# Five chain products of an RWKV-7 time mixing on all four 64x64 quarters of TensorE

### Which function is being tuned?

```python
def rwkv7_scan(r, decay, k, v, kk, a):
    def step(state, inp):
        r_t, w_t, k_t, v_t, kk_t, a_t = inp
        sa = jnp.einsum("bhvk,bhk->bhv", state, -kk_t)
        state = (state * w_t[:, :, None, :]
                 + sa[..., None] * (kk_t * a_t)[:, :, None, :]
                 + v_t[..., None] * k_t[:, :, None, :])
        y = jnp.einsum("bhvk,bhk->bhv", state, r_t)
        return state, y
...
def first_block(x, mem, ...):
    proj = rms_norm(h, norm_mix_w[l]) @ w_in[l]
    y_rwkv = rwkv7_group(p_rwkv, ...)
    y_diff = diff_attn_group(p_diff, ...)
    h = h + jnp.concatenate([y_rwkv, y_diff], axis=-1) @ w_out[l]
    h = h + memory_cross_attn(...)
    hn = rms_norm(h, norm_mlp_w[l])
    h = h + jnp.square(jax.nn.relu(hn @ w_up[l])) @ w_down[l]
```

### What does the change do?

P2, PT2, P4, PT4 and TT2 are done on all four quarters. P2 and PT2 read their blocks by chunk half and write them by head half (head 0 on partitions 0 to 63); P4, PT4 and TT2 read these by head half and write by chunk half again. Each of them now fills half of two PSUM banks instead of one whole bank. TT2's moving operand must lie by head too, so one product is added for each pair of heads: PTH, P times the identity, on all four quarters, to which VectorE adds the identity as it takes it out of PSUM. PTH stands in TT2's old place in the order, and TT2 moves behind PT4; VectorE's addition of TT2 moves behind P8's issue. The list grows by two entries, so the skew between pairs grows by one. All reads of PSUM get a two-part form.

```diff
-    p.AKT d.RBT p.RKT d.AKT p.P2 d.RKT p.PT2 a.P2 p.X a.PT2 p.TT2 a.X p.P4 d.TT2 p.PT4 a.P4 p.TT3 a.PT4 p.P8 d.TT3 a.P8 p.TT4
+    p.AKT d.RBT p.RKT d.AKT p.P2 d.RKT p.PT2 a.P2 p.X a.PT2 p.PTH a.X p.P4 d.PTH p.PT4 a.P4 p.TT2 a.PT4 p.P8 d.TT2 p.TT3 a.P8 d.TT3 p.TT4
...
-RW_QUAD = ("L", "RBT", "AKT", "RKT", "MT", "RT", "N", "Y")
+RW_QUAD = ("L", "RBT", "AKT", "RKT", "MT", "RT", "N", "Y", "P2", "PT2", "PTH", "P4", "PT4", "TT2")
...
+            to_heads = dict(P2=("PT", "P"), PT2=("P", "PT"), PTH=("P", "I"))
+            to_chunks = dict(P4=("PT2", "P2"), PT4=("P2", "PT2"), TT2=("P2", "PTH"))
...
-                         X=["d.AKT", "a.tV"], TT2=["a.P2", "d.RBT"], P4=["a.PT2"], TT3=["a.P4", "d.TT2"], P8=["a.PT4", "a.P4"],
+                         X=["d.AKT", "a.tV"], TT2=["a.P2", "d.PTH"], P4=["a.PT2"], TT3=["a.P4", "d.TT2"], P8=["a.PT4", "a.P4"],
...
-                elif st in mats:
+                elif st in to_heads or st in to_chunks:
+                    for cp in range(4):
+                        for turn in range(2):
+                            for cpar in range(2):
+                                hh, at_ = cpar ^ turn, (hp, cpar ^ turn, cp, cpar)
+                                if st in to_chunks:
+                                    a_, b_ = (by_row(n, *at_) for n in to_chunks[st])
+                                    last = mm(quad(st, hp, hh, cpar, cp), a_, b_, start=True, stop=True)
+                                else:
+                                    a_, b_ = (by_chunk(n, *at_) for n in to_heads[st])
+                                    last = mm(quad(st, hp, cpar, hh, cp), a_, b_, start=True, stop=True)
+                elif st in in_chunks:
...
+                elif op == "PTH":
+                    mm_done("X", hp)
+                    go(TTO(by_head(s_("PTH")), rw_pair(op, hp), mask2("eye64"), ALU.add))
                 elif op in ("TT2", "TT3", "TT4", "TT5", "TT6"):
-                    go(TTO(s_("TT"), b_[:], s_("TT"), ALU.add))
+                    go(TTO(two(s_("TT")), b_, two(s_("TT")), ALU.add))
```

More of the change, by code:

```diff
@@ L532, in program @@
         SLOT = dict(P=0, Bd=1, B=2, Kd=3, PT=4, O32=5, O64=6, RBT=7, AKT=8, RKT=9, A=10,
-                    P2=1, PT2=3, TT=2, P4=0, PT4=4, P8=1, T=3, Z=4, W=0, G=1, MT=5, N=6, RT=8, X=10, S=3, Y=4,
+                    P2=1, PT2=3, TT=2, PTH=8, P4=0, PT4=4, P8=1, T=3, Z=4, W=0, G=1, MT=5, N=6, RT=8, X=10, S=3, Y=4,
                     cs=5, sw=6, ex=0, inc=4, neg=7, dec=8, a=9, kk=10, t=1, d=2, dsq=5, rs=7)
@@ L561, in tmv @@
                 return tm[hp % 2][i][64 * cpar:64 * cpar + 64, cp, 64 * hh:64 * hh + 64]
-            mats = dict(X=("AKT", "V"), P2=("PT", "P"), PT2=("P", "PT"), PT4=("P2", "PT2"), TT2=("P2", "TT"), P4=("PT2", "P2"), TT3=("P4", "TT"),
-                        P8=("PT4", "P4"), TT4=("P8", "TT"), Z=("O32", "TT"), TT5=("T", "Z"), Z2=("O64", "TT"),
-                        TT6=("T", "Z"), W=("TT", "Atm"), G=("TT", "X"))
+            to_heads = dict(P2=("PT", "P"), PT2=("P", "PT"), PTH=("P", "I"))
+            to_chunks = dict(P4=("PT2", "P2"), PT4=("P2", "PT2"), TT2=("P2", "PTH"))
+            in_chunks = dict(TT3=("P4", "TT"), P8=("PT4", "P4"), TT4=("P8", "TT"), Z=("O32", "TT"), TT5=("T", "Z"), Z2=("O64", "TT"), X=("AKT", "V"),
+                             TT6=("T", "Z"), W=("TT", "A"), G=("TT", "X"))
             feats = dict(L=("A", "B"), RBT=("B", "R"), AKT=("K", "A"), RKT=("K", "R"))
-            tms = dict(Atm=0, Bdtm=1, Kdtm=2, V=3)
             after = dict(zw=[], za=[], dn=[], kk2=["a.sq"], bonus=["d.rk"], tV=[], tA=["d.A"], L=["d.B"],
-                         tBd=["d.Bd"], tKd=["d.Bd"], RBT=["d.Bd"], AKT=["d.Bd"], RKT=["d.Bd"], P2=["d.PT"], PT2=["d.PT"], PT4=["a.PT2", "a.P2"],
-                         X=["d.AKT", "a.tV"], TT2=["a.P2", "d.RBT"], P4=["a.PT2"], TT3=["a.P4", "d.TT2"], P8=["a.PT4", "a.P4"],
+                         tBd=["d.Bd"], tKd=["d.Bd"], RBT=["d.Bd"], AKT=["d.Bd"], RKT=["d.Bd"], P2=["d.PT"], PT2=["d.PT"], PTH=["d.PT"], PT4=["a.PT2", "a.P2"],
+                         X=["d.AKT", "a.tV"], TT2=["a.P2", "d.PTH"], P4=["a.PT2"], TT3=["a.P4", "d.TT2"], P8=["a.PT4", "a.P4"],
                          TT4=["a.P8", "d.TT3"], Z=["d.TT4"], TT5=["a.Z", "d.T4"], Z2=["d.TT5"], TT6=["a.Z2", "d.T5"],
@@ L579, in rwkv_pe, with by_chunk, by_row @@
             sem_of = dict(a="rw_act", d="rw_dve")
-            def operand(name, hp, hh, cp, cpar):
-                if name in tms:
-                    return tmv(tms[name], hp, hh, cp, cpar)
+            def by_chunk(name, hp, hh, cp, cpar):
+                if name == "I":
+                    return C("eye64", slice(64 * cpar, 64 * cpar + 64))
+                if name in ("V", "A"):
+                    return tmv(3 if name == "V" else 0, hp, hh, cp, cpar)
                 return blk(sl(name, hp), hh, cp, cpar)
+            def by_row(name, hp, hh, cp, cpar):
+                return sl(name, hp)[64 * hh:64 * hh + 64, (4 * cpar + cp) * 64:(4 * cpar + cp) * 64 + 64]
             halves = [0]
@@ L603, in rwkv_pe @@
                     continue
-                bank = rw_bank(st, hp)
+                bank = RB[RW_BANKS[(st, hp)][0]]
                 for x in RW_BANKS_AFTER[(st, hp)]:
@@ L644, in rwkv_pe @@
                             for cpar in range(2):
-                                a_, b_ = (operand(n, hp, hh, cp, cpar) for n in mats[st])
+                                a_, b_ = (by_chunk(n, hp, hh, cp, cpar) for n in in_chunks[st])
                                 last = mm(blk(bank, hh, cp, cpar), a_, b_, start=True, stop=True)
@@ L682, in rwkv_pe, with rw_half, rw_wide, two @@
                 out_of_psum(*RW_BANKS_LAST[b])
-        def rw_bank(st, hp):
-            return RB[RW_BANKS[(st, hp)][0]]
+        def rw_half(st, hp, i):
+            return RB[RW_BANKS[(st, hp)][i]][:, 0:256]
+        def rw_wide(st, hp):
+            b = RW_BANKS[(st, hp)][0]
+            if st not in RW_QUAD:
+                return two(RB[b])
+            t = Xall[:, b:b + 2] if b < 4 else Mall[:, b - 4:b - 2]
+            return t[:, :, 0:256]
+        def two(ap):
+            return ap.rearrange("p (b n) -> p b n", b=2)
         def rw_pair(st, hp):
-            b = RW_BANKS[(st, hp)][0]
-            t = Xall[:, b:b + 2, 0:256] if b < 4 else Mall[:, b - 4:b - 2, 0:256]
-            return t.rearrange("p b (c t) -> p b c t", t=64)
+            return rw_wide(st, hp).rearrange("p b (c t) -> p b c t", t=64)
         def quad(st, hp, bank, part, cp):
-            return RB[RW_BANKS[(st, hp)][bank]][64 * part:64 * part + 64, 64 * cp:64 * cp + 64]
+            return rw_half(st, hp, bank)[64 * part:64 * part + 64, 64 * cp:64 * cp + 64]
         def by_head(ap):
@@ L723, in rwkv_act @@
                     act.wait_ge(S["da_y"], 3)
-                    nc.scalar.activation(da_rs[:], rw_bank(op, hp), ACT.Ln, scale=1.0 / P, bias=C("eps5")).then_inc(S["da_ln"], 1)
+                    nc.scalar.activation(two(da_rs[:]), rw_wide(op, hp), ACT.Ln, scale=1.0 / P, bias=C("eps5")).then_inc(S["da_ln"], 1)
                     act.wait_ge(S["da_ln"], 4)
@@ L735, in rwkv_act @@
                     mm_done(op, hp)
-                    go(sl("sw", hp)[:], rw_bank(op, hp)[:], ACT.Sigmoid, bias=V("w_decay0", hp))
+                    go(two(sl("sw", hp)[:]), rw_wide(op, hp), ACT.Sigmoid, bias=V("w_decay0", hp))
                 elif op == "za":
                     mm_done(op, hp)
-                    go(sl("a", hp)[:], rw_bank(op, hp)[:], ACT.Sigmoid, bias=V("a0", hp))
+                    go(two(sl("a", hp)[:]), rw_wide(op, hp), ACT.Sigmoid, bias=V("a0", hp))
                     if hp == 3:
@@ L769, in rwkv_act @@
                     mm_done(op, hp)
-                    go(tm[hp % 2][("tA", "tBd", "tKd", "tV").index(op)][:].rearrange("p c f -> p (c f)"),
-                       rw_bank(op, hp)[:], ACT.Copy)
+                    go(two(tm[hp % 2][("tA", "tBd", "tKd", "tV").index(op)][:].rearrange("p c f -> p (c f)")),
+                       rw_wide(op, hp), ACT.Copy)
                 elif op == "N":
                     mm_done(op, hp)
-                    nc.scalar.activation(sl("S", hp)[:, 64:128], rw_bank(op, hp)[:, 0:64], ACT.Copy)
+                    nc.scalar.activation(sl("S", hp)[:, 64:128], rw_half(op, hp, 0)[:, 0:64], ACT.Copy)
                     go(by_parity(sl("N", hp)[:]), rw_pair(op, hp), ACT.Copy)
@@ L780, in rwkv_act @@
                     mm_done(op, hp)
-                    go(sl("rs", hp)[:], rw_bank(op, hp)[:], ACT.Ln, scale=1.0 / 64, bias=C("epsgn"))
+                    go(two(sl("rs", hp)[:]), rw_wide(op, hp), ACT.Ln, scale=1.0 / 64, bias=C("epsgn"))
                 elif op == "grs":
@@ L786, in rwkv_act @@
                     mm_done(op, hp)
-                    go(sl("Z" if op == "Z2" else op, hp)[:], rw_bank(op, hp)[:], ACT.Copy)
+                    go(two(sl("Z" if op == "Z2" else op, hp)[:]), rw_wide(op, hp), ACT.Copy)
         def rwkv_dve(dve, lo, fill_out):
@@ L810, in mask2 @@
```

(12 more changed lines are left out.)

### What does the profiler show before the change?

The page is one execution under the profiler, slowest core; times in us unless marked ns, Lnnn a source line. Parts: engine busy times, 40 slices in busy tenths (PEclk is TensorE's granted clock), DMA queues, the critical chain, the costliest instruction groups (busy, mean ns, idle before and its releaser), DMA issues.

```text
span 1989.9 us, 33005 instructions
## 1 busy us (share of the span) xinstructions
PE 1944.7 (98%) x14082; PEld 1661.4 (83%) x14082; DVE 1334.0 (67%) x1751; ACT 838.3 (42%) x1257; POOL 118.8 (6%) x126
## 2 busy tenths in 40 slices
PE   8999899999999999999999999999999999999998
PEld 6877777778788988987989889889886678889897
DVE  5476667565578776758545687767666658777765
ACT  4233634244345443445324444434444644434432
POOL 1155000000000000001000000000002200000000
PEclk9999999999999999999999999999999999999999
DMA  8212214025513332324221223323332112333331
GB/s 264 86 64 80 94 34 137 15 95 100 113 47 102 107 106 86 106 77 137 85 88 40 64 85 107 106 85 106 106 122 85 48 43 85 106 96 99 102 104 45
DMA packets 138641, 182.12 MB, mean 92 GB/s; under 512 B 4853, under 2 KB 103365, under 8 KB 138112
## 3 DMA queue, kind: packets, MB, share of 16 engines
q1 hardware_dynamic: 135392, 168.91, 26.3%
q0 software_dynamic: 3104, 11.11, 2.7%
HBM read 172.66 MB, written 7.34 MB: 90 GB/s over the span
## 4 chain that ended last, share of the span: by engine, by line
PE 92%; DVE 5%; ACT 2%; issue 1%; DMA 1%; SPq 0%; DVEq 0%; ACTq 0%
PE X L1521 20%; PE M L1433 18%; PE M L1434 18%; PE M L1435 18%; PE X L646 2%; PE M L1494 1%; PE M L1495 1%; PE M L1496 1%; PE M L646 1%; PE M L1845 1%; PE X L1833 1%; DVE w_lo L2305 1%; PE X L1822 1%; PE X L1433 1%; PE X L1435 1%
## 5 line engine op out<-in xcount | busy, mean ns | idle before, releaser
L1434 PE MATMUL M<-u,raw_lo 128*128 128x512 f32 x728 | 287.9, 396 | 0.0
L1433 PE MATMUL M<-u,w_hi 128*128 128x512 f32 x728 | 287.9, 395 | 0.0
L1435 PE MATMUL M<-u,w_hi 128*128 128x512 f32 x728 | 286.1, 393 | 0.0
L1929 ACT ACTIVATE w_hi<-raw 128x2048 fp32r<-128x2048 f32 x113 | 215.5, 1907 | 89.7 <-PE M L1496 43.5
L1984 ACT ACTIVATE us<-X 128x256 f32<-128x256 f32 x156 | 60.2, 386 | 427.2 <-PE X L1521 427.2
L2455 DVE TENSOR_TENSOR h<-h,M 128x512 f32<-128x512 f32 x184 | 123.6, 684 | 145.0 <-PE M L1435 144.9
L1521 PE MATMUL X<-t,w_hi 128*128 128x256 f32 x936 | 173.2, 282 | 0.0
L1435 PEld LDWEIGHTS M<-u,w_hi 128*128 128x128 f32 x728 | 137.7, 189 | 32.8
L1433 PEld LDWEIGHTS M<-u,w_hi 128*128 128x128 f32 x728 | 136.8, 188 | 30.8
L1434 PEld LDWEIGHTS M<-u,raw_lo 128*128 128x128 f32 x728 | 136.7, 188 | 29.8
L2305 DVE TENSOR_TENSOR w_lo<-raw,w_hi 128x2048 fp32r<-128x2048 f32 x56 | 128.1, 2287 | 35.5 <-ACT w_hi L1929 35.5
(11 more groups left out here) (549 smaller groups left out, 4586.3 us busy)
## 6 DMA issues: line engine op xcount, KB each, us to landing
raw<-in_w_up_dram SPq DMA_DIRECT2D x48, 1024.0 KB, 5.4
raw<-in_w_down_dram SPq DMA_DIRECT2D x48, 1024.0 KB, 5.1
raw<-in_w_in_dram SPq DMA_DIRECT2D x12, 1024.0 KB, 8.2
raw<-in_a_w_in_dram SPq DMA_DIRECT2D x12, 1024.0 KB, 5.4
h<-in_x_dram SPq DMA_DIRECT2D x16, 256.0 KB, 8.1
raw<-in_w_mk_dram SPq DMA_DIRECT2D x4, 1024.0 KB, 5.1
raw<-in_w_mv_dram SPq DMA_DIRECT2D x4, 1024.0 KB, 5.4
raw<-in_w_out_dram SPq DMA_DIRECT2D x4, 1024.0 KB, 7.1
```

What stands on the lines that cost most here:

```text
L1433: mm(dst, wh, xh, start=start, stop=False)
L1434: mm(dst, wl, xh, start=False, stop=False)
L1435: return mm(dst, wh, xl, start=False, stop=stop)
L1929: nc.scalar.activation(hi_of(n)[:, :, :], raw[:, n % 4], ACT.Copy).then_inc(S["w_hi_ready"], 1)
```

### How long did it take before?

| what | value |
|---|---|
| median of 3 runs | 1989.49 us (1988.53 to 1989.57) |
| the profiled execution's own time | 1991.69 us |
| its span | 1989.9 us |
| TensorE (PE) busy | 1944.7 us, 98% of the span |
| VectorE (DVE) busy | 1334.0 us, 67% |
| ScalarE (ACT) busy | 838.3 us, 42% |
| share of PE in the chain that ended last | 92% (DVE 5%, ACT 2%) |
| line 646 (the chain products) in that chain | 2% into X, 1% into M |

### What happened to the run time?

| kernel | median | runs |
|---|---|---|
| before | 1989.29 us | 6, from 1988.12 to 1989.72 |
| changed | 1996.59 us | 6, from 1993.41 to 1997.66 |

The account below looks back on a forecast made before the run. TensorE was taken to bound the program, with chain products sometimes waiting on ScalarE's copies and VectorE's additions. Gains of 0.2 to 0.4 us in each of three pairs and 0.3 to 1.1 in the first, about 1.5 together, gave 1988.2 us (1984.8 to 1991.8).

Parts of the forecast that it names:

- The work that the change saves: Chain products in time mixing: 0.935 us on two quarters, 0.52 on four; 6.2 us less over four pairs, the most possible.
- The estimate for the first pair: First pair of heads, with no earlier pair's output ahead: a gain of 0.3 to 1.1 us.
- The same order holds: Last three pairs: the second pair's order of waits applies to each, leaving a gain of 0.2 to 0.4 us each.
- VectorE's fixed sequence: Second pair: PTH's addition follows the first pair's output, then TT2 and a second 0.68 us addition; waiting takes the products' savings.
- the second bank of each product: First pair: two banks a product make more products wait for a copy; counted within its 0.3 to 1.1 us gain.
- The clock as the way to a slower end: Last three pairs: idle stretches of about 2 us lower TensorE's clock, about 1.7 us each, ending at 1993 us; slower 0.09.

### Why was the prediction wrong?

**The cause.** The change takes about 6 us of work off TensorE and adds 11 us of waits (13.9 us before, 24.9 us after, in the stage). The main cause is the longer list. It has two entries more, while the skew between the pairs grew by one, so one half of each pair comes one place later against the next pair; and it makes two additions by VectorE out of one. With the products left on two quarters, this list alone costs 12.8 us. The four quarters, which take 10 us of work off that kernel (six products of four pairs, 0.42 us each), give back only a part of them, 5.5 us by the medians: in three pairs two of the products now wait for a PSUM bank, 6.0 us in all, and only some of that is made good by waits that go elsewhere. By the ratio to the kernel before:

| products | pairs meet as before | one place later |
|---|---|---|
| old, one bank | 1 | 1.0043 |
| old, two banks reserved | 0.9998 | not run |
| new list with PTH, on two quarters | 1.0035 | 1.0065 |
| new list with PTH, on four quarters | 1.0032 and 1.0029 | 1.003, the change |

Each interval reaches 0.0009 to 0.0013 to either side. In time, the one place costs the old products 8.2 us (1997.90 against 1989.68 us). The whole list change without four quarters costs 12.8 us (2003.58 against 1990.74 us), 3.7 us of it the work of the added product. Four quarters then give back 5.5 us of that by the medians, down to 7.3 us (1996.59 against 1989.29 us), 7.0 us by the ratios and 7.7 us between the two profiles.

**The work that the change saves: right.** A product was put at 0.935 us on two quarters and 0.52 us on four, together 6.2 us less over four pairs. Measured starts on four quarters lie 0.51 us apart, and TensorE's busy time fell by 6.6 us, some of which may come from one stretch less at the lower clock. The estimate for the first pair, which has no previous pair's output ahead of it, was a gain of 0.3 to 1.1 us; its first state step came 0.86 us earlier.

**"The same order holds": wrong, and the step that failed.** The prediction took the order around the chain for unchanged and left a gain of 0.2 to 0.4 us in each of the last three pairs; a cost of the order stood in its sum at nothing. But the list grew by two entries and the skew by one, and one place with the old products alone costs 8.2 us. (The sum has a slip besides: 1.5 us off 1989.49 us is 1988.0, not 1988.2 us. It changes nothing.) TensorE's idle time, summed from the trace over stops of more than 0.15 us, for the stretches in which the chain runs from the squares P2 and PT2 to Z, and for the rest of the stage:

| kernel | chain | rest |
|---|---|---|
| before | 1.9 us | 9.2 us |
| old products, two banks reserved | 4.5 us | 7.7 us |
| old products, one place later | 5.2 us | 12.4 us |
| the change on two quarters | 6.9 us | 13.5 us |
| the change on two quarters, pairs as before | 3.1 us | 11.9 us |
| the change | 11.1 us | 11.0 us |
| the change, pairs as before | 11.0 us | 9.0 us |

The shift alone adds 3.3 us of waits in the chain and 3.2 us outside it, with the old products. At the same order, going from two quarters to four adds 4.2 us of waits in the chain and takes 2.5 us off the rest.

**VectorE's fixed sequence and the banks: the right mechanisms, mis-sized.** The prediction said that PTH's addition would stand behind the previous pair's gate step, with TT2 and a second addition behind it, and that this would take most of the gain. So it went: in the second pair the gate step's operation ended at 288.35 us, PTH's addition at 288.95 us, and TT2 followed. More than that work stood behind it. PT4 shared a bank with the gate step (1.23 us of waiting in each of three pairs), X took the bank of the variance (0.78 us in each of three), and TT3 was now TT4's neighbour, so that its addition lay open (0.88 us in each of four pairs; none before in the second). The prediction did name the second bank of each product as a source of waits, but reckoned it in for the first pair alone, where those two do not come. A run without two operations of VectorE's sequence had no wait ahead of PT4 in the second pair, which shows what held it; its time, 1995.23 us with a wide spread, shows no clear gain.

The Trainium skill, "TensorEngine Tiling (Array Packing)", "PSUM Bottleneck", says that tiling speeds up TensorE but not the copies out of PSUM, which may become the limit after a fourfold speedup. The trace agrees already at 1.8 times: here a product took 0.51 us and a copy 0.60 us.

The Trainium skill, the same page, "Gotcha 1: PSUM Pressure", says that different row tiles write to different banks, and each product on four quarters takes two here. That this presses on the allocation is seen with two banks reserved for the old products: PT2 waited 1.27 us for a copy in each of three pairs, though the time did not show it (ratio 0.9998). With the products on four quarters and the old alignment the same wait of 1.27 us comes in three pairs.

**The clock as the way to a slower end: not the cause.** The prediction gave 1993 us if new idle stretches lowered TensorE's clock. The profiled execution of the changed kernel had one stretch at 1.2 GHz in the stage (mean clock 0.72 in a window of 6 us), the one before had two (0.76 over 7 us and 0.72 over 6 us). The loss is there without it. Nor did the six runs of the changed kernel have a low clock: 0.996 to 0.998 over the whole execution, where thirteen runs of the kernel before, on one chip, had 0.994 to 0.999.

**What stays open.** Giving the pairs of the changed kernel their old alignment took 2 us of idle time off the rest of the stage, yet the ratio stayed (1.0032 and 1.0029), and the chain waited as long as before (11.0 us). There PT2 and PT4 waited for banks, 1.27 and 0.85 us in each of three pairs, and TensorE stopped for 2.88 us in one profile and 3.00 us in the other, in the middle of PT4 of the third pair, while the DMA engines were full; from then to 344 us it ran at 1.2 GHz. So restoring the one place does not undo the loss; the place costs 8.2 us with the old products, and what it costs with the new ones is not shown. With the products on two quarters the stop was 0.97 us at the old alignment and 1.22 us one place later, in the change as given 0.39 us (in PT2), in the kernel before 0.15 us (in P8). The clock takes a part there too: both profiles have 0.994 over the whole execution, that of the kernel before 0.996. That TensorE then lacked its next instructions, which it takes faster on four quarters and which come by DMA as well (the profile's page has a queue of instructions with 1.85 MB), was only argued. How much of the loss of the change as given belongs to the place and how much to the second addition cannot be split further: one after the other they cost 8.2 and 7.8 us, together 12.8 us. The profiles account for 4.9 of the 7.3 us between the medians.

### What carries over to other kernels?

Where engines work down fixed lists, an added entry is a change to the order of everything behind it: put the merged orders of before and after side by side for every engine, and look at what now stands beside what. Restoring the alignment alone was not enough here (ratio 1.0032), so the banks belong in the same comparison. A faster product is worth its time only up to the next in-order release, so look for what releases the one after it. Where buffers are given out by order, a local repair moves waits elsewhere: setting TT3 one place earlier took away a wait of 0.88 us in each of three pairs, but another product then waited 3.3 us for a busy bank, and the kernel ran no faster (2000.59 us).

### What did the runs show of the hardware that was not expected?

TensorE can stop in the middle of a product, after 13 of its 32 records, for 2.88 and 3.00 us, while the DMA engines' share is 1.01 to 1.06; the profile calls it issue. A full DMA alone does not bring it: the kernel before had a share of 1.03 to 1.07 from 332 to 344 us and stopped for 0.15 us. In both profiles with the long stop the clock fell to 1.2 GHz during it and stayed there through several microseconds of dense work (busy 4.00 of 4.00 us, clock 0.50 and 0.52).

The releaser that a row names can be the wrong one where an instruction waits for several: the row named ScalarE for PT4's 1.23 us, and it was VectorE's read of another bank, 0.11 us before the start.
